# Attention sums in three buffers for part of the units, output weights loaded at other places, queries ahead of the turned tiles

## The edit

There are three parts. The first gives the attention sums a third SBUF buffer for units 32 to 69, in the space that the pooling branch used in steps 0 to 7 and that the output rounds use from step 18 on. The second loads the first half of the output weights (WO0) in steps 22 and 23 at other places, and all of the second half (WO1) behind the group sums of chunk 0, where two of its pieces were issued in step 23 and two behind it. The third orders the beginning otherwise: the queries of head pairs 2 and 3 stand ahead of turned tiles 5 and 6, the flips of the masks ahead of tile 7, ScalarE asks for rows 5 to 8 once the fourth piece of weights (number 3) is there, where it was the fifth, and the spread of the third scale batch may use all eight PSUM banks, where it had four.

```diff
--- before.py
+++ after.py
@@ -120,6 +120,18 @@
 
 
 LEAD = 8
+
+
+def buffer_of(u):
+
+
+    return (u - 32) % 3 if 32 <= u < 70 else u % 2
+
+
+def stores_before(u, k):
+
+
+    return sum(1 for v in range(u) if buffer_of(v) == k)
 
 
 AHEAD = [("x", c, i) for c in range(2) for i in range(8)]
@@ -164,7 +176,7 @@
     tr = lambda t: [("tr", t, i) for i in range(2)]
     out = [("rb", 0), ("rb", 1)] + [("v", 0, t) for t in range(5)]
     out += [("k", 0, p, i) for p in range(4) for i in range(2)] + [("q", 0, 0), ("q", 0, 1)]
-    out += tr(5) + [("q", 0, 2)] + tr(6) + [("q", 0, 3)] + tr(7) + [("fl", 0, p) for p in range(4)] + tr(8)
+    out += [("q", 0, 2), ("q", 0, 3)] + tr(5) + tr(6) + [("fl", 0, p) for p in range(4)] + tr(7) + tr(8)
     return out + [("wf", kc) for kc in range(8)] + [("rb", 2)] + [("u", 0, t) for t in range(5)]
 
 
@@ -214,7 +226,7 @@
             else:
                 self.projections([key], 8)
         keys = prologue()
-        n = keys.index(("rb", 2))
+        n = keys.index(("u", 0, 0))
         self.projections(keys[:n], 8)
         self.projections(keys[n:], 4)
         for S in range(NSTEP):
@@ -422,7 +434,7 @@
     qb = [at(f"qb{i}", QB + 4096 * i, [128, 4, T], BF16) for i in range(2)]
     psb = [at(f"psb{i}", PSB + 2048 * i, [128, 2, T], BF16) for i in range(2)]
     pmb = [at(f"pmb{i}", PMB + 2048 * i, [128, 2, T], BF16) for i in range(2)]
-    odb = [at(f"odb{i}", ODB + 4096 * i, [128, 2, T], F32) for i in range(2)]
+    odb = [at(f"odb{i}", o, [128, 2, T], F32) for i, o in enumerate((ODB, ODB + 4096, UR))]
     rb = [at(f"rb{i}", RB + 3072 * i, [128, 640], F32) for i in range(3)]
     ur = at("ur", UR, [128, 9, T], BF16)
     band = at("band", BAND, [128, 8, 144], BF16)
@@ -546,7 +558,7 @@
     CONV.update({(8 + n, 1): (2, n) for n in range(6)})
     LOADW = {(9 + i, 2): ("AG", i) for i in range(4)}
     LOADW.update({(13 + n // 3, 1 + n % 3): (("GA1", "GB0", "BG", "GA0", "GB1", "PAB0", "PAB1")[n // 4], n % 4) for n in range(28)})
-    LOADW.update({(22 + (2 + n) // 4, (2 + n) % 4): (("WO0", "WO1")[n // 4], n % 4) for n in range(6)})
+    LOADW.update({at: ("WO0", n) for n, at in enumerate(((22, 0), (22, 2), (22, 3), (23, 0)))})
     lw_need = {n: 64 for n in LAST_W}
     sq_at = {t: n + 1 for n, (_, t) in enumerate(SQUARES)}
     batch_of = {S: b for b, S in STEP_OF.items()}
@@ -616,7 +628,7 @@
         def spill(u):
 
             S, p = u // 4, u % 4
-            g, s, k = S // 8, S % 8, u % 2
+            g, s, k = S // 8, S % 8, buffer_of(u)
             sp.wait_ge(*K.at["od", u])
             o = 512 * s
             for j in range(2):
@@ -679,8 +691,8 @@
 
         def rows_in(g):
 
-            for k in range(2):
-                sp.wait_ge(("spd", k), 32 * (32, 32, 48)[g])
+            for k in range(3):
+                sp.wait_ge(("spd", k), 32 * stores_before((64, 64, 96)[g], k))
             r = (1, 4, 16)[g]
             for k in range(2):
                 src = bass.AP(ds_d, 32768 * g + 256 // r * k, [[4096, 8], [512 // r, r], [1, 256 // r]])
@@ -698,7 +710,8 @@
 
         def spilled(u):
 
-            sp.wait_ge(("spl", u % 2), 32 * (u // 2 + 1))
+            for k in range(3):
+                sp.wait_ge(("spl", k), 32 * stores_before(u + 1, k))
 
         def x_in(c, i):
             n = 4 * c + i
@@ -763,8 +776,7 @@
                     pooled_in(0, 0)
                     pooled_in(0, 1)
 
-                    for b in (62, 63):
-                        spilled(b)
+                    spilled(63)
                     rows_in(0)
                     rows_in(1)
                 if S == 23 and p == 1:
@@ -995,6 +1007,8 @@
             pe.wait_ge(*K.at["e", "q", S, p])
             for i in range(len(kparts(S))):
                 pe.wait_ge(*K.at["e", "k", S, p, i])
+            if u == half == 0:
+                pe.wait_ge(*K.at["rbe", 2])
             if S < LEAD:
                 if half:
                     pe.wait_ge(*K.at["exp", u, 0])
@@ -1380,7 +1394,7 @@
             ACT.dma_start(out=pd_d.ap()[8 * g:8 * g + 8, :], in_=pvx[8 * g:8 * g + 8, g, :]).then_inc(sem("pdw"), 16)
         for t in range(5):
             evac(("v", 0, t))
-        act.wait_ge(("stg0", 4), 16)
+        act.wait_ge(("stg0", 3), 16)
         rows(9)
         convert(5)
         for t in range(5, 9):
@@ -1612,10 +1626,10 @@
 
         def sums(u):
             dve.wait_ge(*K.at["pv", u, 1])
-            if u >= 2:
-                dve.wait_ge(("spl", u % 2), 32 * (u // 2))
-                dve.wait_ge(("spd", u % 2), 32 * (u // 2))
-            DVE.tensor_copy(out=odb[u % 2][:, :, :], in_=od[:, :, :]).then_inc(sem("od"), 1)
+            k = buffer_of(u)
+            dve.wait_ge(("spl", k), 32 * stores_before(u, k))
+            dve.wait_ge(("spd", k), 32 * stores_before(u, k))
+            DVE.tensor_copy(out=odb[k][:, :, :], in_=od[:, :, :]).then_inc(sem("od"), 1)
 
         def first_denominators(g):
 
@@ -1645,6 +1659,9 @@
         def normed(c, dc):
 
             n = 4 * c + dc // 2
+            if n == 0:
+                for name in ("spl", "spd"):
+                    dve.wait_ge((name, 2), 32 * stores_before(70, 2))
             dve.wait_ge(("xt", n % 2), 16 * (n // 2 + 1))
             dve.wait_ge(("r2", c % 2), 16 * (c // 2 + 1))
             if c >= 3:
@@ -1712,8 +1729,8 @@
                 convert(3)
             if key == ("k", 0, 2, 0):
                 convert(4)
-            if key in (("q", 0, 0), ("q", 0, 1)):
-                row_cast(5 if key[2] == 0 else 6)
+            if key in (("q", 0, 2), ("q", 0, 3)):
+                row_cast(key[2] + 3)
             if key == ("wf", 0):
                 diagonals(2)
             evac(key)
@@ -1915,14 +1932,13 @@
                         pool.wait_ge("cvP", 12)
                     elif name == "WO0":
                         pool.wait_ge(*K.at[last_use[22]])
-                    elif name == "WO1":
-                        pool.wait_ge(("apo", 0), 16 * 16)
-                        pool.wait_ge(*K.at[last_use[23]])
                     load_last(name, piece)
-        for piece in (2, 3):
-            load_last("WO1", piece)
         for p in range(4):
             group_sums(0, p)
+        pool.wait_ge(("apo", 0), 16 * 16)
+        pool.wait_ge(*K.at[last_use[23]])
+        for piece in range(4):
+            load_last("WO1", piece)
         for c in range(8):
             for oc in range(8):
                 if c == 0 and oc in (0, 1, 5, 6):
```

## What the kernel has to compute

```
h = rmsnorm(x) * norm_gain
a_in, a_gate, q, k, v, b_gp, g_logits = split(h @ w_in)      # 1024 -> 8192 columns
y_a = (multiscale_pool(a_in, w_pool, pool_scale) * silu(a_gate)) @ w_proj_a
# attention: 3 groups x 8 heads of 64, windows of 129 keys at strides 1, 4, 16,
# relative bias, groups merged by their softmax denominators
y_b = (dilated_attention(q, k, v, rel_bias) * silu(b_gp)) @ w_proj_b
gates = sigmoid(g_logits + b_gate)                           # two of 1024
x = x + (gates[0] * y_a + gates[1] * y_b) @ w_out
return rmsnorm(x) * final_gain
```

## Where the time went without the edit

| | before |
|---|---|
| median of 3 runs | 1396.41 us (1395.44 to 1400.31) |
| profiled execution, its own time | 1397.47 us |
| span of its slowest core (core 0) | 1396.2 us |
| spans of all eight cores | 1384.4 to 1396.2 us |
| granted TensorE clock, core 0 | 0.987 |
| TensorE matmul busy | 1328.9 us (95%) |
| VectorE busy | 833.2 us (60%) |
| ScalarE busy | 605.9 us (43%) |
| GpSimd busy | 367.7 us (26%) |
| chain that ended last | TensorE 80%, DMA 7%, issue 3%, VectorE 3%, sync queue 3%, ScalarE 2% |

### One profiled run, no edit

How to read it: one execution, slowest core, us unless ns; L and a number is a source line. 1 busy time by engine, 2 the same in 40 slices (tenths; PEclk the granted TensorE clock), 3 DMA queues, 4 the chain that set the end, 5 groups by cost and what they waited for, 6 DMA issues and landing times.

```text
span 1396.2 us, 26137 instructions; the slowest of 8 cores (1384.4 to 1396.2 us)
## 1 busy us (share of the span) xinstructions
PE 1328.9 (95%) x8760; PEld 672.4 (48%) x8912; DVE 833.2 (60%) x1195; ACT 605.9 (43%) x844; POOL 367.7 (26%) x329
## 2 busy tenths in 40 slices
PE   7899999999989999999899969999999999999997
PEld 3444444544545555555555534444444444444443
DVE  5635555544545565555556568947685858684635
ACT  4355556544533333333233342235344535444445
POOL 1002221122033333111111014615252515242420
PEclk9899999999999999999999999999999999999999
DMA  8657777765566778768688587666566657544442
GB/s 266 179 115 196 186 182 171 196 143 117 141 140 123 151 145 151 124 117 152 107 157 139 96 175 206 145 179 165 175 165 176 175 163 181 170 133 143 122 151 90
DMA packets 160625, 216.68 MB, mean 155 GB/s; under 512 B 48830, under 2 KB 94407, under 8 KB 160368
## 3 DMA queue, kind: packets, MB, share of 16 engines
q1 hardware_dynamic: 116592, 141.18, 36.8%
q0 software_dynamic: 31536, 39.72, 19.8%
q10 hardware_dynamic: 12368, 34.11, 8.2%
HBM read 203.21 MB, written 50.94 MB: 182 GB/s over the span
## 4 chain that ended last, share of the span: by engine, by line
PE 80%; DMA 7%; issue 3%; DVE 3%; SPq 3%; ACT 2%; POOL 1%; ACTq 0%; DVEq 0%; POOLq 0%
PE p_pj L894 11%; PE p_pj L902 9%; PE p_st L1076 7%; PE p_pj L913 5%; PE p_od L1035 5%; PE p_pj L910 4%; PE p_st L894 4%; PE p_st L1098 4%; PE p_od L1076 4%; PE p_pj L1076 4%; PE p_st L1087 4%; PE p_st L989 3%; DMA o_scr<-s_odb 3%; PE p_st L1020 2%; PE p_st L913 2%
## 5 line engine op out<-in xcount | busy, mean ns | idle before, releaser
L1323 ACT ACTIVATE s_psb<-p_st 128x1024 bf16<-128x1024 f32 x192 | 182.4, 984 | 271.0 <-PE p_st L1020 150.4
L902 PE MATMUL p_pj<-s_xnb,s_ws 128*128 128x320 bf16 (+2 forms) x990 | 165.2, 316 | 0.4
L1866 POOL TENSOR_TENSOR s_merged<-s_mg 128x512 bf16<-128x512 f32 x64 | 87.6, 1369 | 263.8 <-DVE s_mg L1664 256.6
L894 PE MATMUL p_pj<-s_ws,s_xnb 128*128 128x512 bf16 x619 | 146.4, 380 | 10.9 <-issue 9.0
L1609 DVE TENSOR_TENSOR s_pmb<-s_psb,s_masks 128x1024 bf16<-128x1024 bf16 x128 | 91.0, 711 | 90.8 <-ACT s_psb L1323 90.3
L1618 DVE COPY s_odb<-p_od 128x1024 f32<-128x1024 f32 x96 | 117.1, 1220 | 28.9 <-DMA o_scr<-s_odb 18.5
L902 PEld LDWEIGHTS p_pj<-s_xnb,s_ws 128*128 128x128 bf16 x992 | 93.9, 97 | 66.8 <-issue 3.6
L1876 POOL TENSOR_TENSOR s_o<-s_o,s_o 128x512 f32<-128x512 f32 x60 | 102.4, 1707 | 83.4 <-DMA s_o<-o_scr 78.8
L1035 PE MATMUL p_od<-s_pmb,s_va 64*128 64x192 bf16 (+2 forms) x1920 | 108.9, 229 | 12.9 <-DVE s_odb L1618 10.2
L1835 POOL TENSOR_SCALAR s_ws<-s_stg,s_cst 128x512 bf16<-128x512 f32 x48 | 75.9, 1590 | 150.9 <-DMA s_stg<-w_in 150.9
L1819 POOL DMA_DIRECT2D s_xnb<-x_res x64 | 40.2, 633 | 224.7 <-ACT s_psb L1323 204.1
(11 more groups left out here) (257 smaller groups left out, 2183.2 us busy)
## 6 DMA issues: line engine op xcount, KB each, us to landing
o_scr<-s_odb SPq DMA_DIRECT2D x192, 128.0 KB, 4.6
s_o<-o_scr SPq DMA_DIRECT2D x90, 256.0 KB, 6.2
s_rowb<-x ACTq DMA_DIRECT2D x38, 512.0 KB, 7.9
s_xt<-x_nat SPq DMA_DIRECT2D x32, 512.0 KB, 5.6
s_xnb<-x_res POOLq DMA_DIRECT2D x48, 320.0 KB, 7.7
s_xres<-x SPq DMA_DIRECT2D x28, 512.0 KB, 5.5
out<-s_xres SPq DMA_DIRECT2D x28, 512.0 KB, 3.0
s_stg<-w_in ACTq DMA_DIRECT2D x12, 1024.0 KB, 9.9
```

What stands on the lines that cost most here:

```text
L894: ins = PE.matmul(out, lhsT=xtokens(S, t, dc), rhs=w[:, 2, dc, :] if kind == "v" else wai[:, dc, :], start=(dc == 0), stop=(dc == 7))
L902: ins = PE.matmul(out[:, 0:n], lhsT=w[:, 0, dc, 128 * p:128 * p + 128], rhs=x[:, dc, c0:c0 + n], start=(dc == 0), stop=(dc == 7))
L1323: ACT.activation(out=psb[n % 2][:, :, 0:m], in_=st_of(u, half)[:, :, 0:m], func=AF.Exp, scale=0.125).then_inc(sem("exp"), 1)
L1866: POOL.tensor_tensor(out=merged[c % 2][:, oc, :], in0=mg[m % 2][:, 0, :], in1=mg[m % 2][:, 1, :], op=ALU.add).then_inc(sem("mrg"), 1)
```

## On the chip

Faster: a run takes 0.79% less time than it did.

| | before | after |
|---|---|---|
| median of 4 runs | 1397.03 us (1395.44 to 1400.31) | 1387.1 us (1385.23 to 1388.09, and one of 1635.35) |
| ratio, 95% interval | 1 | 0.9921 [0.9895, 0.9948] |
| spans of the cores | 1384.4 to 1396.2 us | 1371.8 to 1384.2 us |
| slowest core, its TensorE clock | core 0, 0.987 | core 7, 0.992 |
| TensorE clock, mean of eight cores | 0.989 | 0.993 |

The medians are 9.9 us apart, and the ratio says 0.8% less. One run of the kernel after (1635.35 us), two of the sixteen of the kernel before that the experiments share, and one of the kernel with the third buffer alone fell in a slow state with a lower clock on part or all of the chip: the medians count them, the ratios do not. The two busy times of the table are not to be compared: the trace of core 0 before lacks 152 of the 8912 matmul records.

The account below looks back on a forecast made before the run. The prediction took TensorE, busy for 95% of the span, as the bound. Its terms for the slowest core, 4.5 + 4.3 + 1 + 3 + 1 = 13.8 us, gave 1382.6 us; it predicted 1383 us, range 1375 to 1392.

Parts of the forecast that it names:

- That TensorE is the bound and only its waits can be won: Whole kernel: TensorE is busy for 95% of the span, so the change, removing no matmul, can only close single gaps.
- The beginning, forecast as 4.5 us gained: Start: row request about 2.3 us earlier, query evacuations off VectorE's chain, no bank wait, perhaps a microsecond given back; 4.5 us.
- The other two pieces of the 4.5 us: Start: two query evacuations leave VectorE's chain (0.7 us each); the spread of scales no longer waits 2.1 us for its bank.
- The rival that was named: Row requests delay start's query weights, WO1's load delays chunk 1's read-back: 1400 us; no own chance, slower by over 0.5% 0.03.
- The third buffer, forecast as 4.3 us in step 8: Step 8: with three buffers the copy of the sums should not wait 4.27 us for its buffer's store; 4.3 us gained.
- The further microsecond near step 17: Near step 17: a smaller wait of the same sort, for a buffer's store, may give 1 us.
- The seam, forecast as 3 us for the copies and 1 us behind them: Step 23 and behind: output weights stop sharing DMA with the stores, nearer 3 us on the slowest core; earlier group sums 1.
- The first term: Step 23, copies of units 92 to 95: 5 of core 0's 8.9 us wait, nearer 3 us for the slowest of eight.
- The second term: Behind the copies of step 23: earlier group sums add 1 us.

## Afterwards

### Why the prediction was right on the time and wrong on the beginning

The forecast was 1383 us in a range of 1375 to 1392; the kernel took 1387.1 us (ratio 0.9921 [0.9895, 0.9948]). The gain came out at 9.9 us, where the terms summed to 13.8. The cause of the measured gain is waits on transfers that went away at two places, and the half clock that TensorE was granted during and after them: with only the output weights' loads moved, the kernel took 1391.76 us (ratio 0.9948), and with only the third buffer 1395.64 us (ratio 0.9965). Multiplied, the two ratios make 0.991, near the 0.992 of the whole change. Its beginning took something away, since an earlier row request there cost more than the new order gave: with that request back where it was, the ratio was 0.9886.

That the time fell inside the range is partly luck. In the mean over the cores the beginning missed its term by 8.6 us, and what stood in no term, or in too small a one, made up for 6.6 of them: above all the matmuls that no longer ran at half clock, the wait for the denominators, and 2.2 us behind the seam.

- **That TensorE is the bound and only its waits can be won** held. Its matmul time is 95% of the span before and 97% after, and every stretch that changed by 3 us or more is one in which a wait came or went (the first share is a little low, as that trace lacks 152 matmul records). What the prediction put at nothing is what a wait does to the matmuls behind it. In the mean over the eight cores TensorE's idle time fell by 5.0 us (48.8 to 43.8), and the same matmuls took 6.8 us less (1341.1 to 1334.3), as the granted clock rose from 0.989 to 0.993. On core 0 the clock fell to half, 1.2 GHz, in an idle time of 4.8 us in step 8 and stayed there for over 5 us of work behind it.

- **The beginning, forecast as 4.5 us gained, lost 4.1 us** (first exponential at 76.6 us before and 80.7 after, mean of eight cores). This is the step that failed. Its reasoning was that rows asked for 2 us earlier land 2 us earlier and that the weights in flight pay about 1 us. Of the four rows the first two landed no earlier (44.7 and 47.8 us in the mean, before 44.8 and 47.1), the last two by 3.7 and 4.5 us. The weights paid 7.0 us: the last piece was converted from 47.6 us in the mean instead of 40.6. And that piece gates more than the rows do. All four query projections need it, and behind it in GpSimd's program stand the loads for the folded pooling weights. With the request alone moved early, on the kernel before, the last piece was as late (48.5 us) and the first exponential 3.9 us later; with the request put back in the whole change, the first exponential came at 75.3 us. So the early request costs 3.9 to 5.4 us by itself, by single executions; three kernels with the same old beginning differ by 1.2 us at this landmark (76.6 to 77.8). The other two pieces of the 4.5 us, the query evacuations moved off the chain and the banks, can only be judged together: with the request as before, the new order of the beginning stands at 75.3 against 76.6 us, a gain of 1.3 us, no more than that difference, where the forecast had 1.4 + 2.1 us for them. They were not run alone. The wait for the bank of the scales did fall, from 2.1 or 2.2 us to 0.8 on every core with the whole change, but a projection then waited 1.0 to 2.3 us for a result of the same stage.

- **The rival that was named had the right mechanism.** The prediction called "row requests delay the query weights" the strongest way to a slower kernel, and priced it in the sum at a microsecond. It was real and cost 4 to 5 times as much, but the other parts outweighed it.

- **The third buffer, forecast as 4.3 us in step 8**, was right in mechanism and a little small. The stretch of units 31 to 39 fell by 6.2 us in the mean, the same with the buffer alone. The wait itself was sized well: in all eight cores VectorE had waited for a store at unit 34, and TensorE's idle time in the stretch fell by 4.0 us (4.7 to 0.7). The term that was missing is the clock. The matmuls of the stretch took 59.2 us at a granted clock of 0.96 before and 57.0 at 1.00 after, which is the other 2.2 us. Other executions with two buffers took 61.1 and 62.6 us for the stretch, so the gain lies between 3.4 and 6.2 us. The further microsecond near step 17 did not come. The two waits there, before, are those of units 70 and 73, and from unit 70 on there are two buffers again. The stretch of units 67 to 91 moved by 0.6 us in the mean (177.6 to 177.0), and by as much with only the weights moved.

- **The seam, forecast as 3 us for the copies and 1 us behind them**, gave 3.2 and 3.8 us. The first term is right: the stores of step 23 landed in 2.8 us (median) instead of 4.7 on core 0 once the weight loads were out of the step, and VectorE's wait of 7.7 us for one of them is gone. The second term was too small, for two reasons. The rows that the sum used were those of core 0, where TensorE had no wait for the denominators; on core 2 it waited 5.2 us for them and on core 7 3.4 us, and in the mean the idle time of this stretch fell by 1.5 us (1.9 to 0.4). The larger part, 2.2 us, is the clock: the matmuls of the stretch took 20.3 us at 0.89 before and 18.1 at 0.97 after. Why core 0 had no such wait was not tested; it had waited longest at the copy just before.

- **One late store is left.** The slowest core's span fell by as much as the mean (12.0 us, 1396.2 to 1384.2, and 11.8). The slowest core of the kernel after still lost 3.2 us to a late store at unit 73, where there are two buffers again, and its clock fell to 0.50 behind it: it took 180.3 us from unit 67 to 91, where four cores took 175.4. Its timeline has the copy of the sums so (start, us, and the idle time before it in brackets):

```profile
677.74 1.22 DVE L1632 COPY s_odb<-p_od 128x1024 f32<-128x1024 f32 x1 [3.18 <-DMA o_scr<-s_odb]
```

This wait falls on some cores and not on others, in every kernel that was profiled (6.4 us on the slowest core with the request put back, 6.7 us on one core with only the loads moved). The kernel before had it too, with 3.1 us at 677.95 us on core 0, and no part of the change gives that copy another buffer.

The stretch from the first gate product to the end is 2.2 us shorter in the mean (537.2 and 535.0 us). The moved loads alone gave 536.4 and the third buffer alone 536.8. The spread over the cores before is 534.6 to 540.3, and the cause of this small part stays open.

The mechanism of the late piece is read from landing times. On core 0 the sync queue had issued the piece by 23.8 us, 10 us ahead of the rows, and still it landed at 45.6. The Trainium skill, "DMA: Bandwidth & Descriptors", section "Queues, rings and completion order", says that a DMA engine takes turns between the queues that have work for it, a packet at a time. By that rule a transfer issued first on one queue has no precedence over a later one on another, and the trace agrees as far as that goes: 2 MB of rows asked for 1.9 us earlier moved the landing of a megabyte that had been issued before them by 7 us. How the turns fall is not what equal turns over all engines would give: from 38.4 to 45.5 us the rows' queue moved 346 packets and the weights' queue 16, the late end of the piece among them. Whether those 16 stood on one or two of the 16 DMA engines is not shown, so why just they were late stays open.

### What to carry to other kernels

Asking for data earlier is not free when something more urgent is still in flight: first find which landing gates the most work behind it, and send the other request behind that landing. Here the same request, moved early, put the first exponential 3.9 us later, and moved back 5.4 us earlier. The gains elsewhere came from a third buffer in front of a slow store and from taking bulk loads out of the last step. Price a wait of TensorE with the clock that it costs: in step 8 the 4.0 us of idle time that were saved took 2.2 us of slow matmuls with them. And where the metric is the slowest of several cores, cut every core's trace at common landmarks and take means by stretch, since the slowest core's own waits overstate some terms (8.9 us at the seam, 3.2 in the mean) and hide others (0 for the denominators, up to 5.2 on its neighbours).

### What the runs showed of the hardware beyond the expected

- Moving a request of four 512 KB rows ahead by 1.9 us on core 0 (34.09 instead of 35.97 us) delayed the landing of the last 1 MB piece of another queue by 7 us. The effect was larger than the shift that caused it, on all eight cores (44.9 us at the latest before, 45.6 at the earliest after). On core 0 that queue moved only 16 packets in the last 7 us before the landing, beside 346 of the rows.
- TensorE's granted clock fell to half while the engine was idle and stayed there into its next work. On core 0 of the kernel before it was 0.50 from about 394 to 401 us behind an idle time of 4.8 us, and from 832 to 840 us behind one of 8.9. In the stretch of units 31 to 39 it was 0.95 to 0.97 on the eight cores before and 1.00 on the eight after.
- The late landing also happens without the early request: one core of the kernel before (44.9 us) and one of the kernel with the third buffer alone (49.5 us) had it.
- With the weight loads out of most of step 23, all eight cores of the kernel after ran units 91 to 95 in 20.3 us; with five more pieces issued from 814 us on (on core 0), the kernel before took 20.8 to 28.1 us for the same units.
